# A new order of the first stage, and later block transposes in the up-projection

### What is the reference?

```python
mod = (silu(c) @ w_ada + b_ada)[:, None, :]
sh1, sc1, gt1, sh2, sc2, gt2 = split(mod, 6, axis=-1)
h = rmsnorm(x, g_pre_mix) * (1 + sc1) + sh1
v_pool, x_conv, gate_b, gate_c = split(h @ w_in)      # 512 columns each
y_pool = pool_mixer(concat([pool_buf, v_pool]))       # windows 2, 4, 8, 16, then a linear map per group
y_conv = gate_b * causal_dwconv(concat([conv_buf, gate_c * x_conv]), conv_w)
mix = concat([y_pool, y_conv]) @ w_out
x = x + gt1 * rmsnorm(mix, g_post_mix)
h2 = rmsnorm(x, g_pre_ffn) * (1 + sc2) + sh2
a, b = split(causal_dwconv(concat([ffn_buf, h2 @ ffn_w_up]), ffn_conv_w), 2)
x = x + gt2 * rmsnorm((silu(a) * b) @ ffn_w_down, g_post_ffn)
# per core: 2048 prompt rows and 64 sample rows of 1024 columns; d_ff is 2816
```

### Which lines change?

`XN_SLOT` gives tile 1 a buffer of its own behind the normalization and lays the tiles anew on the seven buffers. TensorE turns tile 1 ahead of tile 10, and does the scales 1, 2 and the products `start(1, 0)`, `start(2, 0)` ahead of tile 12, scale 3 and `start(3, 0)` ahead of tile 4. The turns go round through banks 4 to 7. The long runs of zeros in `turn` give way to short runs between the steps; those of `fill` add zeros to the running sum of bank 0. ScalarE takes each root right behind its square. VectorE follows the new order. No load is moved in either queue. Further on, VectorE's eight block transposes of the second half's rows stand two items later (behind items 9 to 16 in place of 7 to 14), and two modulations of the second half stand behind the down tiles 3 and 5 in place of 1 and 3. The diff leaves out two small exchanges of neighbouring steps in the convolution of the first mixer chunk.

```diff
@@ -256,14 +256,18 @@
-    TILES = (0, 10, 1, 2, 3, 11, 6, 12, 7, 4, 5, 14, 15, 13, 16, 8, 9)
+    TILES = (0, 1, 10, 2, 3, 11, 6, 7, 12, 4, 5, 14, 15, 13, 16, 8, 9)
     SQUARES = (0, 1, 10, 2, 3, 11, 6, 7, 12, 4, 5, 14, 15, 13, 16, 8, 9)
     PAIRS = (0, 10, 2, 6, 12, 4, 14, 16, 8)
     PAIR_SLOT = {0: 0, 10: 1, 2: 2, 6: None, 12: 0, 4: 1, 14: 2, 16: 0, 8: 1}
     NORM_ON_ACT = tuple(t for t in TILES if t > 7)
+    XN_SLOT = {0: 0, 1: 3, 10: 1, 2: 4, 3: 5, 11: 2, 6: 6, 7: 0, 12: 1, 4: 3, 5: 4, 14: 2, 15: 0, 13: 1, 16: 1, 8: 2, 9: 0}
+
+    ON_SUM = (4, 5, 3, 6)
+
     def xn_slot(t):
-        return t % 7 if t < 8 else t % 3
+        return XN_SLOT[t]
     XN_BEFORE = {t: ([s for s in TILES[:i] if xn_slot(s) == xn_slot(t)] or [None])[-1] for i, t in enumerate(TILES)}
@@ -344,6 +348,10 @@
             for _ in range(n):
                 e.matmul(PSF[:, b, :], ZERO[:, 0:128], ZERO, start=first, stop=first)
+
+        def fill(n):
+
+            warm(n, START[0, 0], False)
         def products(out, pairs, first=True, last=True):
             for i, (left, right) in enumerate(pairs):
@@ -589,41 +597,54 @@
         warm(24, 4, True)
         e.wait_ge(*set_dve.at("identity"))
         turn(PRE_MIX, 0, 4)
-        turn(PRE_MIX, 10, 7, 19)
+        turn(PRE_MIX, 1, 5)
+        warm(4, 0, True)
         scale(0, 7)
-        turn(PRE_MIX, 1, 5)
-        turn(PRE_MIX, 2, 6, 8)
-        turn(PRE_MIX, 3, 7, 2)
-        turn(PRE_MIX, 11, 7)
+        warm(3, 0, True)
+        turn(PRE_MIX, 10, 6)
+        warm(9, 0, True)
+        turn(PRE_MIX, 2, 4)
+        warm(4, 0, True)
+        turn(PRE_MIX, 3, 5)
+        warm(3, 0, True)
         start(0, 0)
-        turn(PRE_MIX, 6, 6)
-        turn(PRE_MIX, 12, 7, 34)
-        scale(1, 7, 4)
-        turn(PRE_MIX, 7, 7, 2)
+        turn(PRE_MIX, 11, 6)
+        scale(1, 7)
+        scale(2, 5)
+        fill(1)
+        turn(PRE_MIX, 6, 4)
         start(1, 0)
-        scale(2, 7)
-        turn(PRE_MIX, 4, 4, 4)
+        start(2, 0)
+        fill(1)
+        turn(PRE_MIX, 7, 5)
+        fill(10)
+        turn(PRE_MIX, 12, 6)
         scale(3, 7)
+        fill(4)
+        start(3, 0)
+        fill(10)
+        turn(PRE_MIX, 4, 4)
+        fill(1)
         turn(PRE_MIX, 5, 5)
-        start(2, 0)
-        start(3, 0, 2)
+        fill(4)
         start(0, 1)
         turn(PRE_MIX, 14, 7)
         start(1, 1)
         start(2, 1)
         scale(4, 7)
         start(3, 1)
+        start(4, 0)
         scale(5, 7)
-        start(4, 0)
+        start(4, 1)
+        start(5, 0)
         scale(6, 7)
-        start(5, 0)
-        start(4, 1)
-        scale(7, 7, 1)
+        start(5, 1)
         start(6, 0)
+        start(6, 1)
+        scale(7, 7)
+        fill(1)
         turn(PRE_MIX, 15, 7)
         start(7, 0)
-        start(5, 1)
-        start(6, 1)
         start(7, 1)
         turn(PRE_MIX, 13, 1)
         conv_unit(0, 0, 0, 7)
@@ -1056,17 +1077,17 @@
         act(STAT[:, 7, 17:18], EPSB, AF.Sqrt)
         e.wait_ge(*set_dve.at("identity"))
         square_x(0)
+        root(PRE_MIX, 0)
         square_x(1)
-        root(PRE_MIX, 0)
         root(PRE_MIX, 1)
         square_x(10)
         root(PRE_MIX, 10)
         norm_x(10)
         square_x(2)
+        root(PRE_MIX, 2)
         square_x(3)
-        root(PRE_MIX, 2)
+        root(PRE_MIX, 3)
         square_x(11)
-        root(PRE_MIX, 3)
         root(PRE_MIX, 11)
         square_x(6)
         norm_x(11)
@@ -1078,8 +1099,8 @@
         root(PRE_MIX, 12)
         norm_x(12)
         square_x(4)
+        root(PRE_MIX, 4)
         square_x(5)
-        root(PRE_MIX, 4)
         root(PRE_MIX, 5)
         square_x(14)
         root(PRE_MIX, 14)
@@ -1417,7 +1438,7 @@
             e.wait_ge(*v_in.at(g, c))
             if c == 0:
                 e.wait_ge(*set_pool.at("halo", g))
-                e.wait_ge(*turned.at(PRE_MIX, 3 + g))
+                e.wait_ge(*turned.at(PRE_MIX, ON_SUM[g]))
             else:
                 e.wait_ge(*scan.at(g, c - 1))
                 if c > 1:
@@ -1697,53 +1718,53 @@
         e.tensor_tensor(VD[:, 16:24], VD[:, 8:16], VECS[:, V_GFFN:V_GFFN + 8], ALU.mult).then_inc(*set_dve.up("product"))
         e.tensor_scalar(VD[:, 24:25], VECS[:, V_PSC:V_PSC + 1], 0.5, None, ALU.mult).then_inc(*set_dve.up("half"))
         inverse(PRE_MIX, 0)
+        norm_x(0)
         inverse(PRE_MIX, 1)
-        norm_x(0)
+        norm_x(1)
         copy_turn(PRE_MIX, 0)
+        copy_turn(PRE_MIX, 1)
         inverse(PRE_MIX, 10)
+        scale_in(0)
         copy_turn(PRE_MIX, 10)
-        norm_x(1)
-        scale_in(0)
-        copy_turn(PRE_MIX, 1)
         inverse(PRE_MIX, 2)
         norm_x(2)
+        copy_turn(PRE_MIX, 2)
         inverse(PRE_MIX, 3)
+        norm_x(3)
         inverse(PRE_MIX, 11)
-        norm_x(3)
-        copy_turn(PRE_MIX, 2)
         copy_turn(PRE_MIX, 3)
         modulate(0, 0)
         inverse(PRE_MIX, 6)
         norm_x(6)
+        scale_in(1)
+        scale_in(2)
+        modulate(0, 1)
+        modulate(0, 2)
         copy_turn(PRE_MIX, 6)
         inverse(PRE_MIX, 7)
+        norm_x(7)
+        copy_turn(PRE_MIX, 7)
         inverse(PRE_MIX, 12)
         copy_turn(PRE_MIX, 12)
-        norm_x(7)
-        scale_in(1)
-        modulate(0, 1)
-        copy_turn(PRE_MIX, 7)
+        scale_in(3)
+        modulate(0, 3)
         inverse(PRE_MIX, 4)
+        norm_x(4)
         inverse(PRE_MIX, 5)
-        norm_x(4)
-        scale_in(2)
         norm_x(5)
-        modulate(0, 2)
         copy_turn(PRE_MIX, 4)
-        scale_in(3)
         copy_turn(PRE_MIX, 5)
+        modulate(1, 0)
         inverse(PRE_MIX, 14)
-        modulate(0, 3)
-        modulate(1, 0)
         modulate(1, 1)
         modulate(1, 2)
         modulate(1, 3)
         inverse(PRE_MIX, 15)
         copy_turn(PRE_MIX, 14)
-        inverse(PRE_MIX, 13)
         scale_in(4)
         modulate(0, 4)
         modulate(1, 4)
+        inverse(PRE_MIX, 13)
         scale_in(5)
         modulate(0, 5)
         modulate(1, 5)
@@ -2015,8 +2036,8 @@
                         edge_item(i, ab)
                 if gi == 0 and i == 8:
                     gate_rows(1)
-                if gi == 0 and 7 <= i < 15:
-                    turn_blocks(i - 7)
+                if gi == 0 and 9 <= i < 17:
+                    turn_blocks(i - 9)
             if gi == 0:
                 halo_terms()
             for t in DOWN[gi]:
@@ -2031,9 +2052,9 @@
                     add_rows(t)
                 if gi == 1 and t == 8:
                     sample_ffn()
-                if gi == 0 and t in (1, 3):
+                if gi == 0 and t in (3, 5):
                     for kc in range(KC):
-                        modulate2(t // 2 + 2, kc)
+                        modulate2(t // 2 + 1, kc)
     def gpsimd(e):
         def load_scp(kc):
```

More of the change, by code:

```diff
@@ L1143, in scalar @@
         conv_tap(1, 0)
+        conv_x(0, 2)
         conv_last(0, 1)
+        conv_tap(0, 1)
         conv_x(0, 3)
-        conv_tap(0, 1)
-        conv_x(0, 2)
         conv_halo(0, 2)
@@ L1150, in scalar @@
         conv_tap(0, 2)
+        pool_in(1, 3)
         conv_halo(0, 3)
-        pool_in(1, 3)
         conv_last(0, 3)
@@ L1813, in vector @@
         conv_tap(0, 2, 0)
+        conv_out_rows(0, 2)
         conv_out_rows(0, 1)
-        conv_out_rows(0, 2)
         conv_q(1, 4)
```

### What did one profiled run look like?

One profiled execution on the slowest core, in us unless ns is written; L12 is line 12 of the kernel. 1 busy time (PEld: TensorE's weight loads), 2 busy tenths in 40 slices (PEclk: granted clock), 3 DMA queues, 4 the chain that ended last, 5 costly groups with the idle time before them and its releaser, 6 DMA issues.

```text
span 713.9 us, 12838 instructions; the slowest of 8 cores (709.5 to 713.9 us)
## 1 busy us (share of the span) xinstructions
PE 693.2 (97%) x4080; PEld 330.8 (46%) x4080; DVE 463.8 (65%) x620; ACT 317.9 (45%) x600; POOL 227.7 (32%) x231
## 2 busy tenths in 40 slices
PE   6889999999999999989999999999999999999996
PEld 2445545444444444434444444444445444444443
DVE  1468688665689797699877234167777767749303
ACT  4658434344777855344444210154444445423111
POOL 1011102000878543344444222224334342321320
PEclk9999999999999999999999999999999999999999
DMA  8999799998999799648999834314433341142332
GB/s 227 261 187 185 133 174 196 165 207 189 174 258 307 246 159 184 137 112 145 168 189 199 213 128 169 119 60 84 95 60 60 63 90 26 60 164 79 114 136 75
DMA packets 30450, 107.07 MB, mean 150 GB/s; under 512 B 3824, under 2 KB 9200, under 8 KB 25520
## 3 DMA queue, kind: packets, MB, share of 16 engines
q0 software_dynamic: 9072, 47.71, 40.0%
q1 hardware_dynamic: 21312, 58.53, 26.8%
HBM read 129.12 MB, written 22.72 MB: 213 GB/s over the span
## 4 chain that ended last, share of the span: by engine, by line
PE 80%; DMA 7%; DVE 5%; issue 4%; ACT 2%; DVEq 0%; SPq 0%; ACTq 0%
PE ps L350 73%; DMA trows<-norm_scratch 4%; PE ps L346 2%; PE ps L402 2%; DMA norm_scratch<-xnp 2%; PE ps L369 2%; DVE big L1611 1%; DMA big<-x 1%; DVE ta L1524 1%; PE ps L356 1%; ACT ta L819 0%; DVE ah L1366 0%; ACT L819 0%; DVE q L1507 0%; DVE xnp L1576 0%
## 5 line engine op out<-in xcount | busy, mean ns | idle before, releaser
L350 PE MATMUL ps<-ah,ring 128*128 128x512 bf16 (+2 forms) x2240 | 404.7, 342 | 4.1 <-DVE big L1611 3.1
L350 PEld LDWEIGHTS ps<-ah,ring 128*128 128x128 bf16 x2240 | 187.2, 98 | 214.2 <-issue 7.8
L1611 DVE SCALAR_TENSOR_TENSOR big<-ps,misc,big 128x1023 f32<-128x1023 f32 (+1 forms) x176 | 224.7, 1279 | 60.8 <-ACT halob L819 33.2
L819 ACT ACTIVATE big<-ps,misc 128x1024 f32<-128x1024 f32 x88 | 98.0, 1113 | 148.4 <-PE ps L350 148.4
L2141 POOL TENSOR_TENSOR g<-big 128x1024 bf16<-128x1024 f32 x44 | 104.3, 2369 | 172.1 <-DVE big L1611 86.4
L350 PE MATMUL ps<-wdn,g 128*128 128x512 bf16 (+2 forms) x726 | 152.6, 373 | 0.0
L350 PEld LDWEIGHTS ps<-wdn,g 128*128 128x128 bf16 x726 | 70.1, 98 | 81.8 <-issue 0.4
L819 ACT ACTIVATE big<-ps 128x1024 bf16<-128x1024 f32 (+4 forms) x30 | 28.6, 953 | 131.7 <-PE ps L350 114.5
L1354 DVE RECIPROCAL stat<-stat 128x1 f32<-128x1 f32 (+1 forms) x67 | 10.0, 156 | 118.7 <-ACT stat L819 118.5
L2148 POOL TENSOR_TENSOR big<-big 128x1024 f32<-128x1024 f32 (+1 forms) x15 | 35.2, 2353 | 109.5 <-DVE big L1640 85.3
L350 PE MATMUL ps<-wo,by 128*128 128x512 bf16 x256 | 56.9, 379 | 0.0
(11 more groups left out here) (161 smaller groups left out, 496.7 us busy)
## 6 DMA issues: line engine op xcount, KB each, us to landing
ring<-w_up POOLq DMA_DIRECT2D x22, 1024.0 KB, 10.4
y<-big SPq DMA_DIRECT2D x23, 512.0 KB, 3.8
big<-y SPq DMA_DIRECT2D x16, 512.0 KB, 4.3
big<-x SPq DMA_DIRECT2D x7, 1024.0 KB, 8.6
wdn<-w_down POOLq DMA_DIRECT2D x11, 512.0 KB, 11.8
wg<-w_gate POOLq DMA_DIRECT2D x4, 1024.0 KB, 19.0
big<-x SPq DMA_DIRECT2D x8, 512.0 KB, 11.0
scp<-w_scp POOLq DMA_DIRECT2D x8, 384.0 KB, 7.6
```

The costliest lines, as they stand in the source:

```text
L350: inst = e.matmul(out, left, right, start=first and i == 0, stop=last and i == len(pairs) - 1)
L819: return e.activation(out=out, in_=in_, func=func, **kw)
L1611: e.scalar_tensor_tensor(X[:, d:1024], ps[:, 0:1024 - d], W_FFN[ch][m], X[:, d:1024], ALU.mult, ALU.add).then_inc(*up_tap.up(gi, i, ab, m))
```

### How long did it take before?

| what | before |
|---|---|
| time, median of 3 runs | 715.34 us |
| the profiled execution: its time | 715.45 us |
| the profiled execution: its span, slowest core | 713.9 us |
| spans of the 8 cores | 709.5 to 713.9 us |
| TensorE matmul busy | 693.2 us, 97% of the span |
| VectorE busy | 463.8 us, 65% |
| ScalarE busy | 317.9 us, 45% |
| matmuls over zeros in the whole program | 100, 26.0 us busy |
| mean granted TensorE clock, 8 cores | 0.994 to 0.997 |

### What was predicted before the run?

The prediction took landings to hold TensorE in the first stage, and VectorE's wait for rows from DRAM to hold it in the up-projection: 715.3 - 2.2 - 2.0 = 711.1 us, range 708.8 to 714.2 us.

### What happened to the run time?

Change in run time: -0.26%.

The changed kernel takes 714.45 us, the median of 20 runs, against 716.81 us for the kernel before in the same comparison. The ratio is 0.9974, with a 95% interval of 0.9964 to 0.9984: about 1.9 us faster. (Ratios leave disturbed runs out, so they can differ a little from the quotient of two medians.)

The account below looks back on a forecast made before the run.

Parts of the forecast that it names:

- 2.2 us from the first stage: First stage: doing scales 1 and 2 and their products during the zeros before tile 12 gives back 2.2 us, at most 2.83.
- 2.0 us from the block transposes: Up-projection: two items later the rows have landed, VectorE's 4.3 us wait goes, and TensorE regains 2.0 of 3.1 us.
- gets past tile 5 earlier: First stage: work following tile 5 no longer trails, so products beginning at 44.53 us should begin near 41 us.
- the seven products that it moved as one: First stage: seven TensorE products beginning together at 44.53 us, which should begin near 41 us.
- the ring's weights cap the gain at 2.83 us: First stage's end: weights landed by 54.06 us, work on them began at 56.89 us, so at most 2.83 us returns.
- the lead is carried to that cap: First stage to end: 2.2 us of at most 2.83 us is gained and lasts, TensorE being nearly always busy afterwards.
- waits for late weights: First stage: scales 4 to 7 wait for weights that keep their times, so the gain is 2.2 us, below 2.83.
- landings and not its own work hold TensorE in the first stage: First stage: TensorE is held by landings, with 7.50 us spent on zeros until tile 12 can be turned.
- the 7.50 us of zeros from 28.06 us: First stage: TensorE's zeros until tile 12 can be turned, with scales 1 and 2 and their products standing behind it.
- The clock: First stage: fewer zeros may idle TensorE before tiles 12 and 4; two 1.7 us losses without gains end at 718.7 us.

### Why was the prediction wrong?

The prediction was 711.1 us: 2.2 us from the first stage and 2.0 us from the block transposes. The kernel took 714.45 us and gained about 1.9 us.

**The main cause of the measured gain** is the second part of the change, the block transposes two items later. With this part alone the kernel before took 712.91 us, a ratio of 0.995 (0.9932 to 0.9968); with the new first stage alone it took 716.31 us, a ratio of 1.0012 (0.9996 to 1.0028). What goes is VectorE's stand at the first transpose until the rows are back from DRAM. In the profiled execution of the kernel before this cost TensorE between nothing and 3.1 us, by the core; the 3.1 us fell on the slowest core, which sets the time. The prediction's step that the wait goes, put at 2.0 us of the 3.1 us, was right in kind and somewhat low: the medians with and without this part, 715.53 us and 712.91 us, lie 2.6 us apart, and the interval of the ratio is 2.3 to 4.9 us.

**The step that failed** is the first stage's 2.2 us. It had three links. That TensorE, doing the scales and products of blocks 1 and 2 in a gap that it had filled with zeros, gets past tile 5 earlier was right: the products of the second chunk began at 42.21 us in place of 45.39, 3.2 us sooner on the same core (the estimate, 3.5 us, was close, though the seven products that it moved as one no longer stand together). That the ring's weights cap the gain at 2.83 us was about right as a cap: in the changed kernel with the stage's last steps put back into the old order, the first mixer matmul began 2.5 us sooner than in the kernel before, in the mean of the cores, and one core then waited 0.23 us for the ring. But that the lead is carried to that cap, less some waits for late weights, was wrong: with the whole change the mixer began 0.7 us later in the mean of the cores, and no transfer is among TensorE's waits on the way there. The prediction looked for the loss in the landings and did not read the diff's new order of the stage's last steps, where it was.

In that order the products of a block in chunk 0 stand right behind its scale and three products of the other chunk. Between scale and product lie two VectorE operations: on core 5 the scale of block 4 started at 45.21 us, `scale_in` at 45.67 us, `modulate` at 46.08 us and the products at 46.58 us, and the three products that stood in between, from 45.42 us, were over at about 46.2 us. The shortfall is 0.35 us, three times. The old order issues each scale one step earlier. At the end, the turn of tile 15 waits 0.43 us because it writes the bank that the last scale has just used, and the turn of tile 13 waits 1.33 us for ScalarE to copy the pooling sum out of its bank: the old order had nine products between the last sum of chunk 0 and this turn, the new one has three. Together these are 2.8 us (3 x 0.35 + 0.43 + 1.33), waits for VectorE and ScalarE that the prediction had put at nothing. With only these steps put back into the old order, the mixer began 3.1 us sooner and the kernel took 711.35 us, ratio 0.9927 (0.9908 to 0.9946). So the predicted size was there to be had, but not in the order that the change gives.

The premise of that step, that landings and not its own work hold TensorE in the first stage, was wrong too in the place that it named. It read the 7.50 us of zeros from 28.06 us as the wait until tile 12 can be turned. On core 5 of the kernel before, ScalarE's normalization of tile 12 and TensorE's turn of it are:

```profile
32.94 1.15 ACT L819 ACTIVATE xn<-big,stat 128x1024 bf16<-128x1024 f32 x1 [0.41 <-DVE stat L1354]
...
35.40 0.61 PE L369 MATMUL ps<-idb,xn 128*128 128x128 bf16 x8
```

The tile was ready at 34.09 us, and the zeros held the turn for 1.3 us more (1.3 to 3.4 us on the eight cores, 2.3 us in the mean). In the changed kernel, with fewer zeros there, the turn began at 33.99 us. No run here cuts the zeros and leaves the order, so how much of the lead of 3.2 us comes from fewer zeros, and how much from the work moved into the gap, stays open.

**The clock**, which the prediction named as the strongest way to a slower end (fewer zeros, so a lower clock), is not what held the gain back in the mean. From 10 to 20 us the granted clock was 0.66 to 0.83 on the eight cores of the kernel before, and 0.66 to 1.00 on those of the changed kernel, with fewer zeros. Its weight is on single cores: core 3 of the changed kernel was granted 0.66 there and 0.83 in the next 10 us, began the mixer last, at 58.7 us, and was the slowest at 712.9 us; the other seven ended between 710.8 and 712.3 us. In the kernel before, by contrast, the two cores at 0.66 were not the slowest one, because the wait at the transposes came on top elsewhere.

### What carries over to other kernels?

Moving work of an in-order engine into an idle gap pays only as far as everything behind it stays covered: check each later step for how much independent work stands between a producer, its round trip through another engine, and the consumer, here 1.37 us from the start of a scale to the products behind it. Zeros that fill a wait stand in program order like any other work: compare the end of the run of zeros with the moment at which what it waits for was ready. When a diff holds two changes in different stages, run each alone. A wait that only some cores have can still set the time of a kernel whose metric is the slowest core, so read it on every core before giving it a size.

### What did the runs show of the hardware?

The same instructions at the start do not meet the same clock. With the transposes alone moved, the program of the first stage is that of the kernel before, yet three of its cores were granted the full clock from 10 to 20 us, four 0.83 and one 0.66 (in the kernel before, six 0.83 and two 0.66). Cores 4 and 7 of this kernel in the stretch from 10 to 20 us (length; busy us and instructions of TensorE, its weight loads, VectorE, ScalarE and GpSimd; granted clock, DMA share, GB/s):

```profile
10.00:20.00 10.00, 6.67 (x55) 3.90 (x56) 3.99 (x9) 5.87 (x14) 1.26 (x2) 1.00 1.00 280
...
10.00:20.00 10.00, 7.28 (x28) 3.29 (x29) 1.88 (x5) 5.68 (x13) 1.06 (x2) 0.66 1.01 283
```

The first starts its mixer at 54.9 us, the second at 57.95 us; the three at full clock start at 54.7 to 55.2 us and the four at 0.83 at 56.2 to 56.7 us. Not all of that is the clock: core 4 turned its first tile at 12.06 us and core 7 at 12.72 us. But the 19 zeros that follow took over 2 us longer on core 7 (core 4, then core 7: start us, us):

```profile
12.51 4.26 PE L346 MATMUL ps<-zero 128*128 128x512 bf16 x19
...
13.53 6.59 PE L346 MATMUL ps<-zero 128*128 128x512 bf16 x19
```

On core 7 the next tile was ready at 17.57 us and was turned at 19.95 us, behind these zeros. So of the 3.0 us between the two cores at the mixer, some 0.7 us were there at the first turn, and most of the rest is the clock.

TensorE had been idle between the opening zeros and the first turn. On core 5 of the kernel before it was idle for 4.00 us, the granted clock from 13 to 15 us was 0.50, which is 1.2 GHz, and the eight matmuls of a turn took 1.01 us there against 0.61 us at 2.4 GHz. With the transposes alone moved, the three cores at full clock had been idle for 1.7 to 2.5 us and the other five for 2.7 to 4.2 us. The length of this idle alone does not decide it: with the stage's last steps put back, core 1 was granted 0.66 after 1.94 us and core 0 the full clock after 1.85 us. What else decides it was not tried.

That one kernel meets this start of the clock differently from run to run is what the Trainium skill says too ("TensorE: Matmul & The Clock Gate", section "What's actually happening"). The traces agree: with the same program of the first stage, core 3 was granted 0.66 from 10 to 20 us in the one execution and 1.00 in the other. They show besides that it differs between the cores of one execution.

The return of the rows from DRAM is also uneven: in the kernel before, VectorE waited 0.35 us for them on core 1 and 4.29 us on core 5, and the first transpose began at 291.17 us and at 296.17 us. Why was not tested.
